# A query head's root and its reciprocal stand later in the orders of ScalarE and VectorE

**Profiler page.** How to read it: one execution, slowest core, us unless ns; L and a number is a source line. 1 busy time by engine, 2 the same in 40 slices (tenths; PEclk the granted TensorE clock), 3 DMA queues, 4 the chain that set the end, 5 groups by cost and what they waited for, 6 DMA issues and landing times.

```text
span 1633.3 us, 23688 instructions
## 1 busy us (share of the span) xinstructions
PE 1594.1 (98%) x9384; PEld 1544.4 (95%) x9384; DVE 1046.8 (64%) x1620; ACT 662.2 (41%) x1068; POOL 81.1 (5%) x50
## 2 busy tenths in 40 slices
PE   6999899999999999999999999999999999999998
PEld 5999889989999999999999888798999999999998
DVE  5433665776775587477654666677677747756764
ACT  4532224453343244144332666555424414423431
POOL 3000100000000000000122221000000000000000
PEclk9999999999999999999999999999999999999999
DMA  4122002222222122212223211031231221221222
GB/s 139 52 65 53 26 26 66 60 70 62 69 76 78 58 72 85 71 52 72 84 69 91 56 41 39 12 91 53 65 89 54 84 71 52 72 84 52 78 78 77
DMA packets 197293, 108.11 MB, mean 66 GB/s; under 512 B 5536, under 2 KB 195104, under 8 KB 197184
## 3 DMA queue, kind: packets, MB, share of 16 engines
q1 hardware_dynamic: 195520, 104.61, 22.8%
q0 software_dynamic: 288, 1.57, 0.3%
q10 hardware_dynamic: 1376, 0.42, 0.1%
HBM read 99.51 MB, written 3.15 MB: 63 GB/s over the span
## 4 chain that ended last, share of the span: by engine, by line
PE 92%; DVE 4%; ACT 1%; issue 1%; DMA 1%; ACTq 0%; DVEq 0%
PE unit_ps L574 15%; PE unit_ps L576 14%; PE unit_ps L575 14%; PE unit_ps L875 13%; PE unit_ps L876 13%; PE unit_ps L877 13%; PE unit_ps L1042 2%; PE misc_ps L1009 1%; PE misc_ps L574 1%; PE misc_ps L576 1%; PE misc_ps L575 1%; PE unit_ps L769 1%; DMA w_raw<-in_ab_w_in 1%; DVE w_lo L1491 1%; DVE negmax L1979 1%
## 5 line engine op out<-in xcount | busy, mean ns | idle before, releaser
L875 PE MATMUL unit_ps<-h_pair,w_hi 128*128 128x384 f32 x1232 | 412.9, 335 | 6.8 <-ACT t L1350 4.4
L877 PE MATMUL unit_ps<-h_pair,w_lo 128*128 128x384 f32 x1232 | 411.6, 334 | 0.0
L876 PE MATMUL unit_ps<-h_pair,w_hi 128*128 128x384 f32 x1232 | 411.6, 334 | 0.0
L574 PE MATMUL unit_ps<-pair_b,w_hi 128*128 128x384 f32 x960 | 322.8, 336 | 7.2 <-DVE w_lo L1491 5.0
L576 PE MATMUL unit_ps<-pair_b,w_lo 128*128 128x384 f32 x960 | 320.9, 334 | 0.0
L575 PE MATMUL unit_ps<-pair_b,w_hi 128*128 128x384 f32 x960 | 320.8, 334 | 0.0
L875 PEld LDWEIGHTS unit_ps<-h_pair,w_hi 128*128 128x128 f32 x1232 | 231.2, 188 | 9.5 <-ACT t L1350 5.7
L876 PEld LDWEIGHTS unit_ps<-h_pair,w_hi 128*128 128x128 f32 x1232 | 231.3, 188 | 0.0
L877 PEld LDWEIGHTS unit_ps<-h_pair,w_lo 128*128 128x128 f32 x1232 | 231.2, 188 | 0.0
L574 PEld LDWEIGHTS unit_ps<-pair_b,w_hi 128*128 128x128 f32 x960 | 180.2, 188 | 9.4 <-DVE w_lo L1491 6.3
L1127 ACT ACTIVATE w_hi<-w_raw 128x1024 fp32r<-128x1024 f32 (+3 forms) x83 | 78.7, 948 | 255.3 <-PE unit_ps L576 193.2
(11 more groups left out here) (255 smaller groups left out, 2045.9 us busy)
## 6 DMA issues: line engine op xcount, KB each, us to landing
w_raw<-in_w_gate SPq DMA_DIRECT2D x22, 512.0 KB, 3.9
w_raw<-in_w_up SPq DMA_DIRECT2D x22, 512.0 KB, 5.2
w_raw_more<-in_w_gate SPq DMA_DIRECT2D x22, 512.0 KB, 3.9
w_raw_more<-in_w_up SPq DMA_DIRECT2D x22, 512.0 KB, 5.2
w_raw<-in_w_down SPq DMA_DIRECT2D x24, 384.0 KB, 3.5
w_raw_more<-in_w_down SPq DMA_DIRECT2D x24, 384.0 KB, 3.5
w_raw<-in_ab_w_in SPq DMA_DIRECT2D x16, 512.0 KB, 4.0
w_raw<-in_c_w_in SPq DMA_DIRECT2D x12, 512.0 KB, 3.9
```

Source lines behind the costliest of these rows:

```text
L574: pe.matmul(out, w_hi, m_hi, start=start, stop=False)
L875: pe.matmul(out, hi, m_hi, start=starts and k == 0, stop=False, skip_group_check=True)
L876: pe.matmul(out, hi, m_lo, start=False, stop=False, skip_group_check=True)
L877: last = pe.matmul(out, lo, m_hi, start=False, stop=k == HK - 1, skip_group_check=True)
```

**Starting point.**

| | before |
|---|---|
| time, median of 3 runs | 1636.93 us (1633.57 to 1638.05) |
| time of the profiled execution | 1636.16 us |
| its span in the trace | 1633.3 us |
| PE (TensorE matmul) busy | 1594.1 us, 98% |
| DVE (VectorE) busy | 1046.8 us, 64% |
| ACT (ScalarE) busy | 662.2 us, 41% |
| chain that ended last, by engine | PE 92%, DVE 4%, ACT 1%, issue 1%, DMA 1% |

**Reference program.**

```python
def c_mixer(x, norm_g, w_in, qn_g, kn_g, w_out):
    b_, s_, _ = x.shape
    h = rms_norm(x, norm_g)
    q, k, v = jnp.split(h @ w_in, [ATTN_HEADS * HEAD_DIM, (ATTN_HEADS + KV_HEADS) * HEAD_DIM], axis=-1)
    q = rms_norm(q.reshape(b_, s_, ATTN_HEADS, HEAD_DIM), qn_g)
    k = rms_norm(k.reshape(b_, s_, KV_HEADS, HEAD_DIM), kn_g)
    ...
    q = apply_axial_rope(q, ang_row, ang_col)
    k = apply_axial_rope(k, ang_row, ang_col)
    ...
        sc = jnp.einsum('bqkgd,bskd->bkgqs', qblk, k).astype(jnp.float32) * scale
        pr = jax.nn.softmax(sc, axis=-1).astype(v.dtype)
        return jnp.einsum('bkgqs,bskd->bqkgd', pr, v)
```

**Modification.** For a query head, the event "sums" of PLAN had three readers: TensorE's `head_sums`, ScalarE's `head_root` and VectorE's `head_inverse`. It is now TensorE's alone, in the same slot. ScalarE reads a new event "root", seven slots later, and VectorE a new event "scale", eight slots later. Since a unit has eight slots, a head's root now stands in slot 1 of the next unit and its reciprocal in slot 2. The key heads keep their slots. No instruction, tile or semaphore is added or taken out by the source.

```diff
     _put(_at + 2, "sums", _i)
+    _put(_at + (9 if _kind == "q" else 2), "root", _i)
+    _put(_at + (10 if _kind == "q" else 2), "scale", _i)
...
-                    if what == "sums":
+                    if what == "root":
                         head_root(i)
...
-                    if what == "sums":
+                    if what == "scale":
                         head_inverse(i)
```

**Predicted.** The prediction took TensorE to bound the kernel where the change acts. Six stalls of 1.8 us, 10.9 us over the median known then, with the added table loads taken as hidden, gave 1647.8 us, between 1643.5 and 1651.5 us.

**Outcome.** New time over old: 1.0134, so slower.

The changed kernel took 1658.22 us (median of 4 runs, 1656.58 to 1658.66), the kernel before on the same chip 1635.25 us: a ratio of 1.0134, 95% interval 1.012 to 1.0148, or 23 us more. The forecast was 1647.8 us with a range up to 1651.5 us, 10.9 us over the median known then: slower as forecast, and by twice as much.

What follows compares the result with a forecast made beforehand.

Steps and rivals of the forecast that it cites:

- That TensorE bounds the kernel where the change acts: From 850 to 1060 us TensorE's matmuls wait 0.6 us in all for VectorE, so moving the root gains almost nothing.
- That the sums of a head wait for the root of the head before: Third to eighth head: both use one bank, so sums wait for ScalarE's copy, Sqrt table load (1.28 us) and root (0.27 us).
- That each stand lasts 1.8 us: TensorE, ready for the sums at 956.24 us, would stand until the root is done at about 958.05 us.
- The sum is 6 x 1.8 = 10.9 us: Six stalls of TensorE, some 1.8 us a head, with no catching up expected in the next unit: 10.9 us.
- the added pair of table loads at the end: Last head's root falls between two heads' exponentials, adding 2 x 1.28 us of table loads on ScalarE, taken as hidden.
- The way to the other side: ScalarE reaches the root early, each stall under 0.5 us, at most 3 us in all: about 1638 us; within 0.3%: chance 0.06.

**Why the prediction had the direction right and the size wrong.**

The main cause of the 23 us: in six of the eight query heads TensorE stands still before the column sums, until ScalarE has loaded the Sqrt table and taken the root of the head before. In the changed kernel this waiting adds up to 11.6 us; the prediction had this part, at 10.9 us, and nothing else. Behind five of the six stands TensorE's granted clock falls to half for a few us, which costs about another 10.6 us. With the sums put one slot later too, and root and reciprocal left as late as the change has them, the kernel took 1636.38 us against 1636.27 us of the kernel before.

**That TensorE bounds the kernel where the change acts, so that freeing VectorE gains nothing: right.** With the reciprocal alone moved the kernel took 1636.77 us against 1637.17 us, a ratio of 0.9996 (0.9986 to 1.0005). VectorE's 24.0 us of waiting for the roots turned into 24.7 us more of waiting for the next weights (40.5 instead of 15.8 us).

**That the sums of a head wait for the root of the head before, behind a copy and a table load, on six heads: right.** The changed kernel shows six such waits for that root. A copy in place of the Sqrt, which takes the 1.28 us load away, cut them from 11.6 to 2.5 us in all and the time to 1640.19 us. With the root put ahead of the copy that stood before it (a tile of probabilities, 0.59 us) they were 8.6 us, and the time was 1654.07 us.

The load itself took 1.28 us, and the root began 1.30 us after the load did. The Trainium skill, in "ScalarE: Activation LUTs", section "What ACT_TABLE_LOAD costs", gives about 1283 ns for the load and about 1380 ns more for a drain. With the load the trace agrees; of a drain it shows nothing: the copy ahead ends at 964.77 us and the load starts at 964.78 us, ends at 966.06 us and the root starts at 966.08 us. By the full figure of the Trainium skill the stalls would have been over 3 us a head, as an estimate (1.72 + 1.38 us).

**That each stand lasts 1.8 us: nearly right, in part by luck.** Five lasted 1.72 to 1.80 us. The forecast counted 0.26 us of the copy into the stand, because it took the start of TensorE's weight load for the time at which TensorE is ready; the matmuls ahead of the sums end only at 956.51 us in the kernel before, as the copy does (956.50 us). In the changed kernel the stand begins as the copy ends, and what makes up for this is 0.14 us from the root's end (966.35 us) to the sums (966.49 us). The last stand was 2.88 us. There the unit under way is an early piece of the output projection, with five weight tiles instead of eight, so TensorE comes to the sums sooner: in the kernel before, these sums come 18.5 us after those ahead of them, the others 19.8 us. That ScalarE does not come sooner as well was not tested by itself. The forecast was 10.9 us, the measurement 11.6 us.

**"The sum is 6 x 1.8 = 10.9 us": this is the step that failed.** It priced a stand of TensorE by its own length and left out what the stand does to the clock; the clock is in no term of the sum. In the changed kernel the granted clock over 969 to 973 us, behind one stand, is 0.57 on average, with 0.50 over 970 to 971 us, and eight matmuls that took 3.60 us before took 5.29 us. Over 905 to 1065 us the loss at the lower level sums to about 10.6 us. Three runs bear this out:

- With nine matmuls that nobody reads put into the wait, the stall kept its cause, but TensorE was idle for only 0.03 to 0.13 us on five heads. Those five showed a clock of 1.00, the eight matmuls were back at 3.60 us, and the kernel took 1649.68 us, 13.4 us over the kernel before: near the forecast's 10.9 us, with one fall left on the last head.
- With four such matmuls, which left 0.93 to 1.03 us idle, the clock fell on four of the five heads and the time was 1657.31 us, 20.1 us over the kernel before.
- With the old order and a spare Sqrt that the sums wait for, the stall and the falls were the same and the kernel took 1659.00 us, 22.7 us over the kernel before, without any late root.

The Trainium skill, in "TensorE: Matmul & The Clock Gate", part 1 on the clock gate, says that the clock follows how busy TensorE has lately been and knows two levels, 1.2 and 2.4 GHz. The traces agree in that the granted clock between 905 and 1065 us was 1.00 before the stands and came down to 0.50, and that it fell only behind idle time there.

**That the added pair of table loads at the end is hidden: right for this change.** It is also in the kernel with the sums one slot later too, which ties with the kernel before. With the root put ahead of its copy, or one slot earlier, it was not hidden: there the copy behind it keeps TensorE waiting for 1.4 us.

**The way to the other side, that ScalarE reaches the root early enough for a stall under 0.5 us a head: did not happen here.** It takes the root one slot earlier to come close. That kernel stood 0.50 to 0.59 us on five heads with the clock up, and still took 1646.26 us, 9.1 us over the kernel before: the last head stood 1.66 us, its clock fell, and a copy that the values need came later by the root and its load (the wait of 1.4 us).

**What to carry to other kernels.**

When an instruction moves in one engine's order, look for who waits for it under another name: here a wait that guarded a reused bank, free while the root was a whole unit old, became the critical one when the root stood a slot ahead of it. Where TensorE is busy all the time, price a new stand of it twice, by its length and by the clock behind it, and read the granted clock next to the waits; here the second was about as large as the first. The repair here was to move the waiting instruction along with the one it waits for, which cost nothing, and not to shorten the stand, which recovers the time only in part.

**What the runs showed that was not expected.**

Filling about half of the wait did not give back half of the clock's loss. Over the kernel before, the kernel took 20.1 us more with four matmuls in the wait, 13.4 us with nine and 23.0 us with none.

The fall does not come behind every stand: the stand at 988 to 990 us in the changed kernel, 1.72 us like its neighbours, was followed by values at 3.60 us and a clock of 1.00. Which of equal stands is spared was not settled.
